# Experts on 64 slots each with high and low token parts in one stationary tile, and half of the down weights as plain fp32 products

## The diff under test

Each expert now has its own 64 slots. The tokens of a group are ordered by which two experts they chose, so that the tokens of an expert stand in one run of 64 (expert 0) or in a run of up to 22 and one of up to 42. A stationary tile holds the high parts of 64 tokens in columns 0 to 63 and their low parts in columns 64 to 127; gate and up take two products for each piece of weights (by the weights' high part and by their low part). The rows of the low parts are then copied out by ACT (`low_rows`) and added to the others by one more product (`fold`). In `down`, which still works on 128 tokens, two of the four blocks of an expert are split as before and take three products; the other two are multiplied in fp32 straight from the ring, with no split, and their slots come free when PE has used them. The router makes 24 runs instead of 4, and has more small operations on DVE ahead of `group_ready`. If a run is longer than the slots hold, 16 more passes are run.

```diff
+SLOTS, SINGLE, DOUBLE = 64, 22, 42
+NPOS = 6
+EXTRA = 4
...
-NPASS = 2 * NG + 1
-BANKS_FIRST = {(0, "u"): 2, (1, "g"): 4, (0, "d"): 8}
+NPASS = (1 + EXTRA) * NG
+
+
+def plain_block(j):
+
+    return UNITS[j // 4][1] == "d" and j % 2 == 1
+
+
+SPLIT_BLOCKS = [j for j in range(PASS_BLOCKS) if not plain_block(j)]
+PLAIN_BLOCKS = [j for j in range(PASS_BLOCKS) if plain_block(j)]
+PASS_UNITS = 2 * len(SPLIT_BLOCKS)
+PASS_PLAIN = len(PLAIN_BLOCKS)
...
-        hgT = [cat[:, 0:2 * D].rearrange("p (k h s) -> p h k s", h=2, s=P)[:, h] for h in range(2)]
-        actT = [cat_cut(2 * D + i * 2 * FF, FC, P) for i in range(2)]
+        slots = [cat[:, b * D:(b + 1) * D].rearrange("p (k m) -> p k m", m=P) for b in range(2)]
+        slot_parts = [[cat[:, b * D:(b + 1) * D].rearrange("p (k h s) -> p h k s", h=2, s=SLOTS)[:, h] for h in range(2)]
+                      for b in range(2)]
+        actT = [cat_cut(2 * D + i * HALF, 2, P) for i in range(2)]
+        low_rows = cat[:, 3 * D:3 * D + 512]
...
+        def wait_released(eng, l, p, first, j):
+
+            if plain_block(j):
+                eng.wait_ge(moe[l]["plain_used"], p * PASS_PLAIN + (first * PASS_PLAIN + PLAIN_BLOCKS.index(j) + 1))
+            else:
+                eng.wait_ge(moe[l]["lo"], p * PASS_UNITS + (first * PASS_UNITS + 2 * (SPLIT_BLOCKS.index(j) + 1)))
...
+            copy(fold_w[:], const_sb[:, SLOTS:SLOTS + P])
...
+                    def lower_rows(e, kind):
+
+                        unit_done(act, l, p, e, kind)
+                        if (e, kind) == (0, "g"):
+                            if not first_pass:
+                                act.wait_ge(m["scattered"], p * 4 - 2)
+                        else:
+                            act.wait_ge(m["folded"], p * 8 + fold_number(e, kind))
+                        copy(low_rows, ps[:, e % 2 if kind == "g" else BANK_U, :]).then_inc(m["gate_out"], 1)
...
+                        copy(actT32[e % 2], rows[:, 2:4, :]).then_inc(m["actT_hi"], 1)
+                        copy(actT[e % 2][0], rows[:, 0:2, :]).then_inc(m["actT_hi"], 1)
...
+                chain(ts(two, t4b, 1.5, None, ALU.is_lt))
+                chain(tt(t4a, two, omega.unsqueeze(1).to_broadcast([P, NT, EPG]), ALU.mult))
+                chain(nc.vector.tensor_reduce(col(2), t4a, X, ALU.add))
+                chain(stt(out=col(3), in0=col(2), scalar=-3.0, in1=col(2), op0=ALU.is_gt, op1=ALU.mult))
+                chain(stt(out=col(4), in0=gmax, scalar=float(NPOS), in1=col(3), op0=ALU.mult, op1=ALU.add))
+                codes = code.unsqueeze(1).to_broadcast([P, NT, NG * NPOS])
+                key = col(4).to_broadcast([P, NT, NG * NPOS])
+                chain(tt(oneh24, key, codes, ALU.is_equal))
+                chain(tt(lower24, key, codes, ALU.is_gt))
...
+                    chain(nc.vector.tensor_reduce(cnt[:, 0:1], runs, X, ALU.max))
+                    ts(cnt[:, 1:2], cnt[:, 0:1], float(DOUBLE), float(EXTRA * NG), ALU.is_gt, ALU.mult)
+                    chain(ts(cnt[:, 3:4], cnt[:, 0:1], float(DOUBLE), None, ALU.is_le))
...
-                    def project(bank, between=lambda q: None, fresh=False):
+                    def project(e, kind, between=lambda q: None):
+
+                        bank = e % 2 if kind == "g" else BANK_U
+                        if kind == "g" and not (first_pass and e == 0):
+                            pe.wait_ge(m["gather_out"], p * EPG + (8 + e))
                         for q in range(8):
-                            w = weights(2, 512)
-                            if fresh and (first_pass or q % 2 == 0):
-                                pe.wait_ge(m["gather_out"], q + 1 if first_pass else p * 4 + (q // 2 + 5))
-                                if first_pass:
+                            between(q)
+                            hi, lo = weights(2, 512)
+                            if first_pass and (e, kind) == (0, "g"):
+                                pe.wait_ge(m["gather_out"], q + 1)
+                                if q == 0:
                                     pe.wait_ge(sorted_out, 8 * l + 1)
                             for k in range(2):
-                                last = product(ps[:, bank, :], pick_parts(hgT, ALL, 2 * q + k), pick_parts(w, ALL, k),
-                                               q == 0 and k == 0, q == 7 and k == 1)
+                                tokens = slots[e % 2][:, 2 * q + k, :]
+                                mm(ps[:, bank, :], tokens, hi[:, k, :], start=q == 0 and k == 0, stop=False)
+                                last = mm(ps[:, bank, :], tokens, lo[:, k, :], start=False, stop=q == 7 and k == 1)
                             last.then_inc(m["used"], 1)
-                            between(q)
+
+                    def fold(e, kind):
+
+                        pe.wait_ge(m["gate_out"], p * (3 * EPG) + (3 * e + (3 if kind == "u" else 1)))
+                        mm(ps[:, e % 2 if kind == "g" else BANK_U, :], fold_w[:], low_rows, start=False, stop=True, skip_group_check=True) \
+                            .then_inc(m["folded"], 1)
 
                     def turn_act(e):
                         pe.wait_ge(m["act_done"], p * EPG + (e + 1))
                         if e == 0:
                             pe.wait_ge(m["misc_out"], p + 1)
+                        else:
+                            pe.wait_ge(m["actT_out"], p * EPG + e)
                         for k in range(FC):
-                            last = turn(ps[:, BANK_T, k * P:(k + 1) * P], act.rearrange("p (j k) -> p k j", k=FC)[:, k, :])
+                            last = mm(ps[:, BANK_T, k * P:(k + 1) * P], act.rearrange("p (j k) -> p k j", k=FC)[0:SLOTS, k, :],
+                                      place[0:SLOTS, e, :], start=True, stop=True)
                         last.then_inc(m["actT_done"], 1)
 
                     def down(e, between=lambda n: None):
-                        pe.wait_ge(m["actT_out"], p * EPG + (e + 1))
+
+                        pe.wait_ge(m["actT_hi"], p * (2 * EPG) + (2 * e + 1))
                         if e == 0 and not first_pass:
                             pe.wait_ge(m["x_moved"], p * 4 + 1)
                         for half in range(2):
-                            for k in range(FC):
-                                between(4 * half + k)
+                            between(3 * half)
+                            j = 4 * UNITS.index((e, "d")) + 2 * half + 1
+                            wait_landed(pe, l, p, j)
+                            for h in range(2):
+                                w = raw_half(moe_slot(l, j), h).rearrange("p (n c) -> p n c", n=2)
+                                for n in range(2):
+                                    last = mm(ps[:, BANK_Y + 2 * half + n, :], actT32[e % 2][:, h, :], w[:, n, :],
+                                              start=e == 0 and h == 0, stop=False)
+                            last.then_inc(m["plain_used"], 1)
...
+                                between(3 * half + 1 + k)
                                 w = weights(2, 512)
+                                pe.wait_ge(m["actT_out"], p * EPG + (e + 1))
                                 for n in range(2):
                                     last = product(ps[:, BANK_Y + 2 * half + n, :], pick_parts(actT[e % 2], ALL, k),
-                                                   pick_parts(w, ALL, n), e == 0 and k == 0, e == EPG - 1 and k == FC - 1)
...
+                                                   pick_parts(w, ALL, n), False, e == EPG - 1 and k == 1)
```

More of the change, by code:

```diff
@@ L66, with first_unit, end_unit, fold_number @@
 BANK_U, BANK_T, BANK_Y = 2, 3, 4
-SCATTER_AT = (2, 6, 10, 13)
+BANK_M = 1
 SCATTER = ((0, 0), (1, 0), (0, 1), (1, 1))
-NPASS = 2 * NG + 1
-BANKS_FIRST = {(0, "u"): 2, (1, "g"): 4, (0, "d"): 8}
+NPASS = (1 + EXTRA) * NG
[5 more added lines that the diff above has]
+PASS_PLAIN = len(PLAIN_BLOCKS)
+def first_unit(e, kind):
+    return 2 * sum(not plain_block(j) for j in range(4 * UNITS.index((e, kind))))
+def end_unit(e, kind):
+    return first_unit(e, kind) + (4 if kind == "d" else 8)
+def fold_number(e, kind):
+    return 2 * e + (kind == "u")
 V_CB, V_LG, V_LB, V_QN, V_KN = 0, CC, 2 * CC, 3 * CC, 3 * CC + 1
@@ L621, in _ @@
                     elif owner < POOL0:
[L622 removed]
+                        wait_released(sp, 0, more, NG - 1, PASS_BLOCKS - (POOL0 - owner))
                     else:
@@ L988, in one_pass @@
                         nc.scalar.activation(ex_e, el, ACT.Exp).then_inc(exp_out, 1)
[L989 to L993, removed]
+                        sorted_from(3)
+                        split(p, 8, 9)
+                        sorted_from(1)
+                        split(p, 9, 10)
+                        sorted_from(4)
@@ new lines, in one_pass @@
+                        split(p, 10, 11)
+                        sorted_from(5)
+                        split(p, 11, 12)
+                        lower_rows(0, "g")
```

(252 more changed lines are left out.)

389 lines of the change are left out of this document (169 added, 220 removed).

## The computation

```python
def hier_moe(x, norm_w, wg, bg, we, be, w_gate, w_up, w_down):
    h = rms_norm(x, norm_w).reshape(-1, D)
    ...                                  # top-1 of 4 groups, then top-2 of that group's 4 experts
    for e in range(N_EXPERTS):           # 16 experts; w_gate, w_up 2048x512, w_down 512x2048
        a = jax.nn.silu(h @ w_gate[e]) * (h @ w_up[e])
        y = y + combine[:, e:e + 1] * (a @ w_down[e]).astype(jnp.float32)
    return x + y.reshape(B, S, D).astype(x.dtype)
```

## Where the time went without the edit

| | before |
|---|---|
| median of 3 runs | 1569.45 us |
| the profiled execution's own time | 1573.5 us |
| its span in the profile | 1571.6 us |
| PE busy | 1542.3 us (98%) |
| DVE busy | 1391.9 us (89%) |
| ACT busy | 1082.8 us (69%) |
| moved by DMA | 471.62 MB, mean 300 GB/s |
| granted TensorE clock, mean | 0.995 |
| SP's queue at the loads of the experts' weights, waiting for `split_lo` | 971.8 us, 374 times |

### Profiler output for the unedited kernel

How to read it: one execution, slowest core, us unless ns; L and a number is a source line. 1 busy time by engine, 2 the same in 40 slices (tenths; PEclk the granted TensorE clock), 3 DMA queues, 4 the chain that set the end, 5 groups by cost and what they waited for, 6 DMA issues and landing times.

```text
span 1571.6 us, 21794 instructions
## 1 busy us (share of the span) xinstructions
PE 1542.3 (98%) x7486; PEld 1268.8 (81%) x7486; DVE 1391.9 (89%) x1696; ACT 1082.8 (69%) x1287; POOL 12.1 (1%) x23
## 2 busy tenths in 40 slices
PE   8999999999999999999999999999999999999998
PEld 8998895677788878888888887778888888888886
DVE  4898989765999999999999987699999999999997
ACT  5444352164878777877877785587877887787785
POOL 0000100000000000000000000000000000000000
PEclk9999999999999999999999999999999999999999
DMA  8974442443999999999999993299999999999993
GB/s 226 366 246 145 153 143 84 168 154 131 328 377 372 369 359 378 372 334 373 384 352 344 384 374 111 84 343 390 371 346 369 374 371 339 376 375 351 368 380 138
DMA packets 159757, 471.62 MB, mean 300 GB/s; under 512 B 20923, under 2 KB 40845, under 8 KB 159285
## 3 DMA queue, kind: packets, MB, share of 16 engines
q1 hardware_dynamic: 158148, 466.85, 81.3%
q10 hardware_dynamic: 1520, 3.63, 0.6%
HBM read 468.34 MB, written 4.21 MB: 301 GB/s over the span
## 4 chain that ended last, share of the span: by engine, by line
PE 88%; DVE 8%; ACT 2%; issue 1%; DMA 1%; SPq 0%; DVEq 0%
PE ps L1784 26%; PE ps L1786 25%; PE ps L1785 25%; DVE split_lo L1093 3%; PE ps L1865 3%; PE ps L1730 2%; PE ps L2112 2%; PE ps L2089 1%; PE ps L1765 1%; DVE work L1138 1%; ACT split_hi L689 1%; DMA ring<-in_w_in_e 1%; PE ps L1885 0%; DVE cat L1093 0%; PE ps L2101 0%
## 5 line engine op out<-in xcount | busy, mean ns | idle before, releaser
L689 ACT ACTIVATE split_hi<-ring 128x1024 fp32r<-128x1024 f32 x860 | 904.5, 1058 | 302.1 <-PE ps L1786 288.0
L1093 DVE TENSOR_TENSOR split_lo<-ring,split_hi 128x1024 fp32r<-128x1024 f32 x860 | 1026.5, 1218 | 95.6 <-ACT split_hi L689 60.9
L1784 PE MATMUL ps<-split_hi,cat 128*128 128x512 f32 (+1 forms) x1744 | 687.4, 394 | 10.2 <-DVE split_lo L1093 5.4
L1785 PE MATMUL ps<-split_lo,cat 128*128 128x512 f32 (+1 forms) x1744 | 677.9, 389 | 0.0
L1786 PE MATMUL ps<-split_hi,cat 128*128 128x512 f32 (+1 forms) x1744 | 677.8, 389 | 0.0
L1784 PEld LDWEIGHTS ps<-split_hi,cat 128*128 128x128 f32 x1744 | 328.4, 188 | 92.4 <-issue 14.3
L1786 PEld LDWEIGHTS ps<-split_hi,cat 128*128 128x128 f32 x1744 | 328.0, 188 | 68.4
L1785 PEld LDWEIGHTS ps<-split_lo,cat 128*128 128x128 f32 x1744 | 328.2, 188 | 63.7
L1784 PE MATMUL ps<-cat,split_hi 128*128 128x256 f32 x384 | 112.0, 292 | 8.3 <-DVE split_lo L1093 8.3
L1785 PE MATMUL ps<-cat,split_hi 128*128 128x256 f32 x384 | 110.6, 288 | 0.0
L1786 PE MATMUL ps<-cat,split_lo 128*128 128x256 f32 x384 | 110.6, 288 | 0.0
(11 more groups left out here) (202 smaller groups left out, 694.6 us busy)
## 6 DMA issues: line engine op xcount, KB each, us to landing
ring<-in_w_gate SPq DMA_DIRECT2D x128, 1024.0 KB, 6.7
ring<-in_w_up SPq DMA_DIRECT2D x128, 1024.0 KB, 6.7
ring<-in_w_down SPq DMA_DIRECT2D x128, 1024.0 KB, 6.6
ring<-in_w_in_e SPq DMA_DIRECT2D x16, 1024.0 KB, 6.9
ring<-in_w_out_e SPq DMA_DIRECT2D x16, 1024.0 KB, 5.1
ring<-in_w_in_e SPq DMA_DIRECT2D x30, 512.0 KB, 4.8
ring<-in_pool_w_o SPq DMA_DIRECT2D x4, 1024.0 KB, 7.3
ring<-in_w_in_e SPq DMA_DIRECT2D x12, 256.0 KB, 6.1
```

Source lines behind the costliest of these rows:

```text
L689: return nc.scalar.activation(out, in_, ACT.Copy, scale=scale)
L1093: return tt(dst, full, hi.bitcast(F32), ALU.subtract)
L1784: mm(out, sh, mh, start=start, stop=False, **how)
L1785: mm(out, sh, ml, start=False, stop=False, **how)
```

## Measured

The kernel now needs 1.8% more time.

| | before | after |
|---|---|---|
| median | 1571.81 us (8 runs, 1569.08 to 1574.01) | 1600.17 us (8 runs, 1596.79 to 1603.82) |
| ratio after to before | | 1.0185 (95% interval 1.0171 to 1.0199) |
| the profiled execution's own time, its span | 1573.5, 1571.6 us | 1600.15, 1598.4 us |
| PE, DVE, ACT busy | 1542.3, 1391.9, 1082.8 us | 1516.5, 1256.0, 983.8 us |
| chain of waits: PE, DVE, issue, ACT | 88%, 8%, 1%, 2% | 69%, 17%, 7%, 4% |

The account below looks back on a forecast made before the run. DMA was to bound the passes: 23 us from a faster stream plus 12 from PE's backlog, 70 for two layers, less about 5 routing and 10 bubbles, leaves 55: 1569 becomes 1515 us, 1492 to 1545 in 8 of 10 cases.

Parts of the forecast that it names:

- sums over a pass: Whole pass of layer 1: PE about 102 us, DVE near 118, ACT near 103; none of the three sets the pace.
- The 134 us and 596 products: One layer 1 pass before the change: PE busy 133.3 of 134 us with 596 products, 225 ns each.
- That DMA would be the bound: Passes after the change: loading 50.3 MB takes 129 to 132 us, so most of PE's 31 us saving becomes waiting.
- The share of 0.98 before: Layer 1 pass before the change: DMA at its limit as well, share 0.98 at 364 GB/s.
- the 380 to 390: Weight stream in a pass after the change: 50.3 MB at 380 to 390 GB/s takes 129 to 132 us.
- The 12 us a layer: After the last load near 1542 us: PE's 20 us backlog shrinks as the ring is nearly empty, giving back about 12.
- The price of a plain fp32 product: Down blocks: 32 plain fp32 products are added in a pass, at about 435 ns each.
- PE's other small work: PE in a pass: 16 scatter products, 8 folds and the placing are counted within its 102 us.
- The router's chain: Routing: the longer chain costs about 5 us for both layers.
- The way to the other side: Passes: DVE and PE ties stall both, 2 us over 134 each, ending near 1590 us; slower by over 0.2%: 0.06.

## Afterwards

### Why the prediction was wrong

It said that DMA would set the pace, at 129 to 132 us a pass, since PE (102 us), DVE (118) and ACT (103) would each have slack, and that PE's saving would turn into 55 us less. The time rose by 28 us.

**The step that failed: sums over a pass in place of stretches.** The main cause of the outcome is that the change unbalanced the kernel, and the plain products did most of it: with all of down split again and the slots kept, the kernel took 1575.3 us in place of 1600.2, 25 of the 28 us. Before, each half block of weights cost PE six products, 1.36 us, in gate and up as in down, against 1.22 us on DVE, so PE was the bound in both (busy 137.7 of the 138.4 us of a pass). After, a half block of gate or up costs PE four products, 0.91 us, and DVE still 1.21 us, so DVE sets the pace there; an expert's down costs PE 12.4 us (eight plain products and 24 fp32r ones) and DVE only four half blocks, 4.9 us, so PE sets it there. That four half blocks of buffer carry little from one to the other is argued; no run had another number. Both ends were shown: with half of the plain products left out the kernel took 1485.1 us in place of 1600.2, and a pass lost 13.6 of their 13.7 us; with DVE's low parts in gate and up made for half of the columns, and PE's work left whole, it took 1511.5 us. The steady pass ended at 139.4 us, against 138.4 before. (The 134 us and 596 products that the forecast took for a pass of the kernel before are a window a little shorter than one: from scatter to scatter it is 138.4 us and 616 products.)

**That DMA would be the bound.** False: with half of the bytes loaded, at 180 in place of 361 GB/s, a pass still took 139.4 us and the kernel 1603.0 us. The share of 0.98 before had been read as a limit; after the change it was 0.95, and no limit. No run halved the loads of the kernel before. With half of the plain products out, the same stream averaged 402 GB/s over a pass, above the 380 to 390 that were forecast as its most. The 12 us a layer that were to come back from PE's backlog behind the last load did not: in layer 1 the loads ended near 1567 us and the last scatter began at 1588.3, 21 us later, where before it was 20 (1542 and 1561.9). The Trainium skill, page "DMA: Bandwidth & Descriptors", section "Specifications", gives about 358 GB/s as a core's limit at HBM, half of a stack's 716; this program runs on one core alone, which moved 402 over that pass, so here the measurement decides.

**The price of a plain fp32 product.** Sized at 0.435 us, it is 0.86 us. The row that it came from counts records (96), and the loops that make it issue 48 products: three projections, four half blocks, two row groups, two token tiles. Two records of 0.43 us make one. So the 32 of a pass take 27.5 us, not 13.9, and one costs more than the three fp32r products (0.68 us) that it replaces. The Trainium skill, page "FP8 and Floating Point Precision", section "TensorE Precision Notes", says that true fp32 takes four passes through the array; the trace agrees roughly, with 0.86 us, 3.8 times the 0.227 us of one fp32r product.

**PE's other small work.** The forecast put no price beside the placing of the activations, and its 102 us leave about 3.5 for it. It takes 32 records of 0.26 us in a pass, 8.2 us, and choosing the slots 2.8 us. With the plain products PE's work came to about 124 us a pass (58 gate and up, 22 and 27.5 down, 8.2 placing, 2.8 choosing, 3.6 scatter, 1.9 folds) in place of the 102 forecast. The 15 us up to 139.4 are in the main PE's waits for low parts (the weight loads' waits sum to 18.4, some of them while products still ran).

**The router's chain.** Sized at 5 us for both layers, ahead of the passes. What lies ahead of the passes grew by 8.4 us with the sorts, and the stretch from the sort to the first scatter grew by 11 us in each layer: the new small DVE operations stand in gate and up, where DVE has become the bound. With 31 of them a layer left out the kernel took 1589.3 us, 11 us less, and TensorE spent 17 us less at half clock; how the 11 us divide between the two stays open.

**The way to the other side** ("the ties between DVE and PE stall both", each pass 2 us longer, near 1590 us) had the right mechanism, but being slower was given a chance of 0.06. Its size was not right everywhere: a steady pass is 1.0 us longer than before, and the first and last passes with what lies ahead of them carry 22 of the 26.8 us between the two profiled spans.

### What to carry to other kernels

Where engines work in a pipeline, write their cost per buffered piece for each stretch, not for the loop: the time is the sum over stretches of the slowest engine, unless the buffer holds as much work as a stretch is out of balance (that last part is argued here, not run). A change that relieves the bound in one stretch only is worth what the next engine there leaves, and small work of that next engine, hidden behind the bound before, can begin to cost time. Before taking an instruction's price from a row, divide its count by what the code issues.

### What the runs showed of the hardware

A DMA share near 1 is not yet a limit. At 0.95 the stream moved 361 GB/s and its halving changed nothing; the same loads moved 402 GB/s at a share of 1.02 when the ring's slots came free sooner.

PE's clock fell where PE waited most. The granted clock had a mean of 0.995 before and 0.987 after. From 371 us to its end the kernel before has no stretch below full clock. The changed one has seven at half (1.2 in place of 2.4 GHz), each of 3.4 or 6.8 us, 30.7 us in all: one of 6.8 us that begins shortly before each sort, as PE came out of a wait of 2.7 to 2.8 us for one of the router's operations on DVE (before, no wait of PE there was over 0.5 us), and the others inside the first passes, where PE also waited for low parts (10.6 us in layer 1). Waiting alone did not bring it: in gate and up at the start of a steady pass PE was busy 46.49 of 49.5 us at a clock of 1.00, in the same part of layer 1's first pass 44.81 of 51.6 us at 0.97. In the sort of layer 1 its cost is seen alone (windows, before and after):

```profile
1002.50:1010.30 7.80, 7.70 (x64) 7.70 (x65) 6.38 (x16) 4.04 (x14) 0.00 (x0) 1.00 0.41 134
```

```profile
1019.00:1028.00 9.00, 9.00 (x67) 8.91 (x66) 6.01 (x17) 4.04 (x16) 0.00 (x0) 0.88 0.36 117
```

The same 64 products of the sort took 7.8 us at full clock and 9.0 us at a mean of 0.88.
